# Scattering a finished block's rows ahead of the next gather, instead of behind it, in the GpSimd loop of both expert stages

**Profile.** One profiled execution on the slowest core, in us unless ns is written; L12 is line 12 of the kernel. 1 busy time (PEld: TensorE's weight loads), 2 busy tenths in 40 slices (PEclk: granted clock), 3 DMA queues, 4 the chain that ended last, 5 costly groups with the idle time before them and its releaser, 6 DMA issues. The chain is left out here.

```text
span 3081.3 us, 39926 instructions
## 1 busy us (share of the span) xinstructions
PE 2685.3 (87%) x12102; PEld 1952.2 (63%) x12103; DVE 1745.0 (57%) x2591; ACT 1239.8 (40%) x1751; POOL 1132.9 (37%) x1117
## 2 busy tenths in 40 slices
PE   5999989697669999999999958888968999964998
PEld 2455446574257888777878846765745666753776
DVE  3767767654257668678686635545462111545763
ACT  2320124521056567667675624146122111315653
POOL 0860022123545556555564521484120000105443
PEclk8999975797789999999999978989989999976999
DMA  7440010323168789999898755100202111426972
GB/s 256 145 141 1 28 55 1 127 83 147 53 238 287 241 281 309 311 317 300 269 342 282 226 144 155 64 1 3 42 14 62 41 41 32 161 103 221 340 225 41
DMA packets 162929, 472.15 MB, mean 153 GB/s; under 512 B 38636, under 2 KB 67936, under 8 KB 142072
## 3 DMA queue, kind: packets, MB, share of 16 engines
q1 hardware_dynamic: 116864, 359.29, 31.4%
q0 software_dynamic: 44416, 107.17, 14.6%
q10 hardware_dynamic: 1544, 4.33, 0.3%
HBM read 419.82 MB, written 95.81 MB: 167 GB/s over the span
## 5 line engine op out<-in xcount | busy, mean ns | idle before, releaser
L1852 PE MATMUL psum<-moe_high,moe_xg_high 128*128 128x512 f32 x960 | 389.4, 406 | 21.8 <-DVE moe_xg_low L1947 11.8
L1854 PE MATMUL psum<-moe_high,moe_xg_low 128*128 128x512 f32 x960 | 377.6, 393 | 0.0
L1942 DVE TENSOR_TENSOR moe_low<-moe_raw,moe_high 128x2048 fp32r<-128x2048 f32 x160 | 359.6, 2289 | 29.2 <-ACT moe_high L1887 28.4
L1853 PE MATMUL psum<-moe_low,moe_xg_high 128*128 128x512 f32 x960 | 374.7, 390 | 0.0
L1887 ACT ACTIVATE moe_high<-moe_raw 128x2048 fp32r<-128x2048 f32 x160 | 297.8, 1918 | 1.5 <-DMA moe_raw<-in_w_e_up 1.3
L1762 POOL DMA_INDIRECT moe_landing<-moe_rows,moe_ig_now x124 | 232.2, 1873 | 108.0 <-POOL moe_ig_now L1759 96.7
L1839 PE MATMUL psum<-moe_high_down,moe_hid_high 128*128 x488 | 204.1, 418 | 26.3 <-DVE moe_hid_low L1957 26.3
L1852 PEld LDWEIGHTS psum<-moe_high,moe_xg_high 128*128 128x128 f32 x960 | 181.4, 189 | 58.9 <-issue 24.8
L1854 PEld LDWEIGHTS psum<-moe_high,moe_xg_low 128*128 128x128 f32 x960 | 180.5, 188 | 42.9
L1853 PEld LDWEIGHTS psum<-moe_low,moe_xg_high 128*128 128x128 f32 x960 | 181.5, 189 | 35.9
L1899 ACT ACTIVATE moe_y_blk<-psum,row_w 128x1024 f32 x124 | 138.1, 1114 | 140.7 <-PE psum L1841 129.4
(11 more groups left out here) (606 smaller groups left out, 5693.4 us busy)
## 6 DMA issues: line engine op xcount, KB each, us to landing
moe_raw<-in_we_gate SPq DMA_DIRECT2D x64, 1024.0 KB
moe_raw<-in_we_up SPq DMA_DIRECT2D x64, 1024.0 KB
moe_raw<-in_we_down SPq DMA_DIRECT2D x64, 1024.0 KB, 8.8
x<-in_w_ada POOLq DMA_DIRECT2D x16, 1024.0 KB, 5.8
moe_raw<-in_w_e_gate SPq DMA_DIRECT2D x16, 1024.0 KB
moe_raw<-in_w_e_up SPq DMA_DIRECT2D x16, 1024.0 KB
moe_raw<-in_w_e_down SPq DMA_DIRECT2D x16, 1024.0 KB
w_ring<-in_w_in SPq DMA_DIRECT2D x10, 1024.0 KB, 7.4
```

The lines of the kernel that those rows point to most:

```text
L1852: pe.matmul(to, x_hi, R(of_k(w_hi, k)), start=(k == 0), stop=False)
L1853: pe.matmul(to, x_hi, R(of_k(w_lo, k)), start=False, stop=False)
L1854: last = pe.matmul(to, x_lo, R(of_k(w_hi, k)), start=False, stop=(k == KD - 1))
L1942: dve.tensor_tensor(R(low[:, at:at + 2048]), raw[r][:, part], hi, ALU.subtract).then_inc(w_low, 1)
```

**Timings so far.**

| | us |
|---|---|
| median of 3 runs | 3083.85 (3083.0 to 3085.57) |
| the profiled execution | 3083.0, span 3081.3 |
| PE busy | 2685.3 (87%) |
| DVE busy | 1745.0 (57%) |
| ACT busy | 1239.8 (40%) |
| POOL busy | 1132.9 (37%) |

**Reference program.**

```python
def body(acc, xs):
    rows, rw, e = xs                       # 128 token numbers, their weights, the expert
    xb = hpad[rows]                        # gather
    y = (jax.nn.silu(xb @ we_gate[e]) * (xb @ we_up[e])) @ we_down[e]
    return acc.at[rows].add(y * rw[:, None].astype(y.dtype)), None   # scatter with add

acc, _ = lax.scan(body, jnp.zeros((nt + 1, D), hf.dtype),
                  (row_tok.reshape(n_blocks, EXPERT_BLOCK), row_w.reshape(n_blocks, EXPERT_BLOCK), block_e))
```

**Patch.** In the loop of GpSimd the scatter of block g moves from behind the gather and `landed` to the head of the iteration. Nothing else changes, and neither does any wait's value.

```diff
                 with pool.Fori(0, pairs) as j:
                     for q in range(2):
                         g = 2 * j + q
+                        scatter(g, q, g + 1, j + 1 + q)
                         pool.wait_ge(moved, g + 2)
                         gather(g + 3, 1 - q)
                         landed(q, j + 2)
-                        scatter(g, q, g + 1, j + 1 + q)
                         free_y(1 - q, j + 1 + q)
```

**Outcome.** The edit cost 0.79% of the run time.

The changed kernel takes 3109.34 us (median; 3108.85 to 3110.84) against 3084.71 us for the kernel before: a ratio of 1.0079, 95% interval 1.0061 to 1.0097, so some 24.6 us slower.

The account below looks back on a forecast made before the run. The prediction took TensorE as nearly full in the expert stages, VectorE just as tight where a block cuts weights. 50 us for tight blocks plus 10 us for the second stage gave 3144 us, shaded to 3140, range 3105 to 3195.

Parts of the forecast that it names:

- VectorE is as tight as TensorE where a block cuts an expert's weights: Expert stages: in 42 blocks VectorE's low part released TensorE's first down product last, though the waits totalled only 20.0 us.
- The post 2 to 3 us late: GpSimd's loop: the post falls at about 1316.3 to 1317.5, while VectorE wanted to start `place` at 1314.39.
- the gather's issue, 1.1 to 2.4 us: GpSimd's loop: estimated issue time of the gather, counted in full ahead of the post to VectorE.
- the 0.18 us counted: GpSimd's loop, behind the scatter: time given to the gather's index copy, ahead of 0.87 us and the gather's issue.
- 1.2 us for each of 42 tight blocks, 50 us: Expert stages: the late post delays VectorE, then TensorE's down products, by 1.2 us per tight block, 50 us in all.
- Where the block before has no cut, or the next has none, slack absorbs the delay: Expert stages: blocks without a weight cut before or next to come lose nothing from the late post.
- 10 us for the second stage: Second stage: the gather now stands behind the scatter's wait for the previous scatter's landing (45.1 us in 13 waits); 10 us added.
- The strongest way to the other side: GpSimd's loop: late post fits VectorE's slack, GpSimd's issues get shorter, time stays at 3083 us; same was given 0.05.

**Why the direction was right and the size was not.**

The main cause of the 24.6 us is the late post: VectorE may copy the next block's rows (`place`) only when GpSimd says that they have landed, and GpSimd now says so behind the scatter, which waits for ScalarE and takes 1.6 to 3.7 us to issue, and behind the index copy of the next gather. VectorE went from no such wait to 70.7 us in 72 blocks over both stages, and where the next weights are cut right behind the copy this delays TensorE's down products. In the old order with this post alone put later, gathers as early as ever, the kernel lost 39.3 us, all of it around experts of one block. With the post moved behind the scatter alone, not behind the index copy and the gather, it lost some 4 us, nothing of it in the first stage. With the changed order kept and the gather's index copy moved ahead of the scatter, so that the post comes earlier, VectorE's wait around the 36 one-block experts of the first stage fell from 23.9 to 1.5 us and the distance between experts (from one cut of down weights on VectorE to the next) from 10.18 to 9.96 us (9.88 before the change). Of the 24.6 us, 10.7 us lie around these 36 experts, 4.9 us around the 26 two-block experts of the first stage, where the late landing of a late gather is the likely source, and 7.2 us in the second stage.

Point by point:

- That VectorE is as tight as TensorE where a block cuts an expert's weights, and that the post then comes later than `place` is wanted: right. TensorE's waits for VectorE's low part of the hidden rows rose from 20.0 to 31.1 us in the first stage.
- The post 2 to 3 us late: mis-sized. Around one-block experts of the first stage `place` waited 23.9 us in 36 cases, 0.66 us each. One step was wrong in it: the forecast let the post wait for the gather's issue, 1.1 to 2.4 us. In 95 of the 124 blocks of the changed kernel the post's record lies 0.12 to 0.22 us ahead of the start of a gather's issue. In a block whose scatter started at 1311.95, the post came at 1316.3 and `place` at 1316.59, 4.6 us after the scatter's start, where the forecast had the post at least 4.9 us after it; and this although the index copy took 0.76 us, not the 0.18 us counted. (It began 2.8 us after the scatter did.) And VectorE, once late, is ready later: in this block 3.75 us after the scatter's start (1315.70 - 1311.95), where before `place` started 3.03 us after it (1314.39 - 1311.36); the forecast compared a post of the new loop with a VectorE of the old one.
- 1.2 us for each of 42 tight blocks, 50 us: this is the term that failed. It measured 0.30 us (10.18 - 9.88) for each of 36 one-block experts, 10.7 us. A wait of 0.66 us became 0.30 us of time, since VectorE had been waiting for ScalarE's high part of the weights behind `place` anyway: around these experts that wait fell from 11.5 to 2.1 us. In the whole first stage it was (before, then changed):

```profile
DVE moe_low L1942 <- ACT moe_high L1887: 22.7, 62, 0.7
```

```profile
DVE moe_low L1942 <- ACT moe_high L1887: 10.9, 27, 0.4
```

- Where the block before has no cut, or the next has none, slack absorbs the delay: right for the late post (19.49 us before, 19.52 us with the late post alone), but the change lost 4.9 us around the 26 two-block experts of the first stage all the same. There the scatter of the second block comes early, and GpSimd's wait for the landing of the gather issued just before it, which was issued later than in the old order, stands last. The timeline of the changed kernel shows one such case:

```profile
1336.60 1.29 POOL L1762 DMA_INDIRECT moe_landing<-moe_rows,moe_ig_now  x1 [0.87 <-POOL moe_ig_now L1759]
...
1342.61 1.06 POOL L1762 DMA_INDIRECT moe_landing<-moe_rows,moe_ig_now  x1 [0.87 <-POOL moe_ig_now L1759]
...
1347.61 0.69 DVE L1953 COPY moe_xg<-moe_landing 128x1024 f32 x1 [1.83 <-POOLq L1768]
1347.86 0.49 POOL L1777 COPY moe_is_now<-idx 128x1 int32 x1 [4.19 <-DMA moe_landing<-moe_rows,moe_ig_now]
```

  The gather issued at 1336.60 was posted as landed only at 1347.3, and `place` waited 1.83 us for it. Put beside the kernel before, expert by expert, the 4.9 us are all in such cases: six of the 26 experts have a `place` that was let go only 3.4 to 5.5 us after the start of the latest gather, and they grew by 5.6 us together, while the other 20 changed by -0.7 us. With the index copy moved ahead, such waits grew and this distance with them. No run took this wait away alone.
- 10 us for the second stage, whose scatters also wait for the landing of the one before: about right, 7.2 us by the distances. With the change in the first stage alone the kernel lost 17 us of the 24.6.
- The strongest way to the other side, shorter issues of GpSimd and slack that takes up the delay: the gather's issues did get shorter (2.24 to 1.07 us, median), but the post does not wait for them; the slack did take up more than half of VectorE's wait, but not all.

With the terms as measured, and with 4.9 us for the two-block experts that the forecast put at nothing, the sum is 10.7 + 4.9 + 7.2 = 22.8 us.

**What to carry to other kernels.**

When one engine posts for another, the place of that post in its own loop is a deadline: ask what every wait ahead of it waits for, and compare the post with the time at which the other engine wants it, both in the new loop. Read from the trace where the post itself is recorded: here it went out as the transfer ahead of it was handed over, not when the issue of that transfer was over. A delay of a tight engine is worth less than its length, because the engine's next wait was partly there before; look up that wait and subtract it before counting blocks. And in a loop whose blocks differ, measure per kind of block: here the loss in one-block experts and the loss in two-block experts moved in opposite directions when one was mended.

**What the runs showed of the hardware.**

GpSimd's issue of the same gather took 2.24 us (median) in the kernel before and 1.07 us in the changed one. In the kernel before, the 76 gathers whose issue fell wholly beside VectorE's cut took 2.17 to 2.70 us, and the 45 that fell clear of it 1.04 to 1.10 us; in the changed kernel none fell wholly beside it. The group lines of the page of before and of the page after (busy us, mean ns) are:

```profile
L1762 POOL DMA_INDIRECT moe_landing<-moe_rows,moe_ig_now x124 | 232.2, 1873 | 108.0 <-POOL moe_ig_now L1759 96.7
```

```profile
L1762 POOL DMA_INDIRECT moe_landing<-moe_rows,moe_ig_now x124 | 132.5, 1069 | 110.1 <-POOL moe_ig_now L1759 97.4
```

The Trainium skill, GPSIMD Engine Reference, Key points, says that GpSimd shares its SBUF interfaces with VectorE and that VectorE instructions with two SBUF inputs contend with it. The cut is such an instruction (two SBUF inputs, 128x2048), and these traces agree, with 2.42 us (median) beside it against 1.07 us clear of it. The other direction did not show: VectorE's cut took 2289 ns in the mean before and 2287 ns after.

A post on GpSimd that stands behind an indirect transfer was recorded 0.12 to 0.22 us ahead of the start of that transfer's issue (95 of 124 blocks in the changed kernel behind the gather, 118 of 124 behind the scatter where it was put there alone).

The granted TensorE clock during the shared expert (750 to 800 us), 0.72 in one profile and 1.00 (2.4 GHz) in another of kernels that are equal up to there, moved that stretch by some 31 us (813.0 against 781.6 us), more than the change itself. In the 50 us before, both show 0.73, and the six other profiles show 0.71 to 0.74 between 750 and 800 us. What sets it is open.
